# Router logits of two mixture-of-experts layers taken from the centred x, chunk by chunk, inside the layer norm

### What is the reference?

```python
def layer_norm(x, g, b):
    xf = x.astype(jnp.float32)
    mu = jnp.mean(xf, axis=-1, keepdims=True)
    var = jnp.mean(jnp.square(xf - mu), axis=-1, keepdims=True)
    return ((xf - mu) * lax.rsqrt(var + LN_EPS) * g + b).astype(x.dtype)

def hierarchical_moe(x, w_group, w_expert, w13, w2):      # 4 groups of 8 experts, TOP_K = 2
    ...
    group_prob = jax.nn.softmax((xf @ w_group).astype(jnp.float32), axis=-1)
    p_group, group_idx = lax.top_k(group_prob, 1)
    expert_logits = (xf @ w_expert).astype(jnp.float32).reshape(n, N_GROUPS, EXPERTS_PER_GROUP)
    ...

def second_block(...):
    for layer in range(DEPTH):
        ...
        h = layer_norm(ALPHA * h + mix, ln_mix_g[layer], ln_mix_b[layer])
        ffn = hierarchical_moe(h, moe_w_group[layer], moe_w_expert[layer], moe_w13[layer], moe_w2[layer])
        h = layer_norm(ALPHA * h + ffn, ln_ffn_g[layer], ln_ffn_b[layer])
    return h
```

### Which lines change?

The router's products of l0 and l1 move ahead of the end of the layer norm. TensorE takes them from the centred x, one chunk after the other, right behind the sums of squares; the four token tiles have a PSUM bank each. The gain is multiplied into the router's weights, and the bias is folded into one row of 36 constants; VectorE does both earlier, between the output products of the mixer in layer 0. The factor per token is turned into a column by four small products (with a product of ones for the constants), copied by ScalarE, and applied to the logits by VectorE. VectorE's multiplication of chunk k now waits until TensorE has read chunk k. The ten idle products of l0 and l1 go; those of m0 stay.

```diff
-                if stage != "m1":
+                if stage == "m0":
                     idle_products(10, 5)
...
             def experts(m, xsrc):
+                stage, rs_ = {"m0": ("l0", rs2), "m1": ("l1", rs3)}[m]
+                w = router[:, int(m[1])]
+                pe.wait_ge(dve_done, seq.at(f"fold{m}"))
+                for k in range(KD):
+                    pe.wait_ge(dve_done, seq.at(f"{stage}.c{k}"))
+                    for t in range(NT):
+                        mm = pe.matmul(psum[:, LOGIT_BANK[t], 0:36], x[:, k, t * P:(t + 1) * P], w[:, k, :],
+                                       start=(k == 0), stop=(k == KD - 1))
+                    mm.then_inc(pe_done, seq.step(f"{m}.lk{k}"))
+                    if k == 3:
+                        pe.matmul(psum[:, 5, NT:NT + 36], ones, bias_rows[:, int(m[1]), :], start=True, stop=True)
+                        pe.wait_ge(act_done, seq.at(f"{stage}.rs"))
+                        for t in range(NT):
+                            mm = pe.matmul(psum[:, 5, t:t + 1], rs_[0:1, t * P:(t + 1) * P], ones[0:1, 0:1],
+                                           start=True, stop=True)
+                        mm.then_inc(pe_done, seq.step(f"{m}.rc"))
                 meet(f"{m}.route")
-                w = s2("router").rearrange("p (l k c) -> p l k c", l=2, c=36)[:, int(m[1])]
-                for t in range(NT):
-                    for k in range(KD):
-                        mm = pe.matmul(psum[:, 0, t * 36:(t + 1) * 36], x[:, k, t * P:(t + 1) * P], w[:, k, :],
-                                       start=(k == 0), stop=(k == KD - 1))
-                mm.then_inc(pe_done, seq.step(f"{m}.lg"))
...
 ScalarE, layer_norm
                 for k in range(KD):
+                    if k == 4 and stage in ROUTED:
+                        act.wait_ge(pe_done, seq.at(f"{ROUTED[stage]}.rc"))
+                        act.activation(s2("ab")[:, 0:NT + 36], psum[:, 5, 0:NT + 36], ACT.Copy)                             .then_inc(act_done, seq.step(f"{stage}.rc"))
                     act.wait_ge(dve_done, seq.at(f"{stage}.n{k}"))
...
 ScalarE, experts
                 meet(f"{m}.route")
-                act.wait_ge(pe_done, seq.at(f"{m}.lg"))
-                act.activation(lg.rearrange("p t c -> p (t c)"), psum[:, 0, 0:NT * 36], ACT.Copy) \
-                    .then_inc(act_done, seq.step(f"{m}.lgs"))
...
 VectorE, layer_norm
                 for k in range(KD):
+                    if stage in ROUTED:
+                        dve.wait_ge(pe_done, seq.at(f"{ROUTED[stage]}.lk{k}"))
                     dve.tensor_tensor(x[:, k, :], x[:, k, :], rs_, ALU.mult) \
                         .then_inc(dve_done, seq.step(f"{stage}.n{k}"))
...
 VectorE, output products of layer 0 and experts
+            def fold_router(m, which):
+                w, weighed = router[:, int(m[1])], rs2[:, 0:KD * 36].rearrange("p (k c) -> p k c", c=36)
+                step(weighed, w, across(norm_rows[:, 2 * which + 1, :], 36), ALU.mult, op=dve.tensor_tensor)
+                dve.tensor_reduce(bias_rows[:, int(m[1]), :], weighed.rearrange("p k c -> p c k"), AX, ALU.add) \
+                    .then_inc(dve_done, seq.step())
+                dve.wait_ge(dve_done, seq.so_far())
+                step(w, w, across(norm_rows[:, 2 * which, :], 36), ALU.mult, op=dve.tensor_tensor, mark=f"fold{m}")
...
                 add_mix("l0", r, psum[:, WO_BANK[r % 4], :])
+                if r in (2, 3):
+                    fold_router(f"m{r - 2}", 2 * (r - 2))
...
             def experts(m):
+                dve.wait_ge(pe_done, seq.at(f"{m}.lk{KD - 1}"))
+                dve.wait_ge(act_done, seq.at({"m0": "l0.rc", "m1": "l1.rc"}[m]))
+                for t in range(NT):
+                    dve.scalar_tensor_tensor(lg[:, t, :], psum[:, LOGIT_BANK[t], 0:36], rs_column[:, t:t + 1],
+                                             bias_logits, ALU.mult, ALU.add).then_inc(dve_done, seq.step())
                 meet(f"{m}.route")
-                dve.wait_ge(act_done, seq.at(f"{m}.lgs"))
```

More of the change, by code:

```diff
@@ L248, in build @@
         conv = sm("conv").rearrange("p (t c) -> p t c", c=4)
+        router = s2("router").rearrange("p (l k c) -> p l k c", l=2, c=36)
+        norm_rows = s2("ln").rearrange("p (a k) -> p a k", k=KD)
+        bias_rows = s2("conv")[:, 0:72].rearrange("p (l c) -> p l c", c=36)
+        rs_column, bias_logits = s2("ab")[:, 0:NT], s2("ab")[:, NT:NT + 36]
+        LOGIT_BANK = (0, 2, 3, 4)
+        ROUTED = {"l0": "m0", "l1": "m1"}
         ring = sb("ring", [P, R, D])
@@ L1154, in experts @@
             def experts(m, xsrc):
-                meet(f"{m}.route")
-                w = s2("router").rearrange("p (l k c) -> p l k c", l=2, c=36)[:, int(m[1])]
-                for t in range(NT):
-                    for k in range(KD):
-                        mm = pe.matmul(psum[:, 0, t * 36:(t + 1) * 36], x[:, k, t * P:(t + 1) * P], w[:, k, :],
-                                       start=(k == 0), stop=(k == KD - 1))
-                mm.then_inc(pe_done, seq.step(f"{m}.lg"))
+                stage, rs_ = {"m0": ("l0", rs2), "m1": ("l1", rs3)}[m]
[14 more added lines that the diff above has]
+                        mm.then_inc(pe_done, seq.step(f"{m}.rc"))
+                meet(f"{m}.route")
                 for i in range(8):
                     t, half = i // 2, i % 2
+                    if i == 0:
+                        for k in range(4):
+                            pe.wait_ge(act_done, seq.at(f"{stage}.x{k}"))
+                    if i == 1:
+                        pe.wait_ge(act_done, seq.at(f"{stage}.x7"))
                     if i >= 4:
@@ L1631, in layer_norm @@
                 act.activation(rs_, rs_, ACT.Exp, scale=-0.5).then_inc(act_done, seq.step(f"{stage}.rs"))
-                g = s2("ln").rearrange("p (a k) -> p a k", k=KD)
                 for k in range(KD):
+                    if k == 4 and stage in ROUTED:
+                        act.wait_ge(pe_done, seq.at(f"{ROUTED[stage]}.rc"))
+                        act.activation(s2("ab")[:, 0:NT + 36], psum[:, 5, 0:NT + 36], ACT.Copy)                             .then_inc(act_done, seq.step(f"{stage}.rc"))
                     act.wait_ge(dve_done, seq.at(f"{stage}.n{k}"))
-                    act.activation(x[:, k, :], x[:, k, :], ACT.Identity, bias=g[:, 2 * which + 1, k:k + 1],
-                                   scale=g[:, 2 * which, k:k + 1]).then_inc(act_done, seq.step(f"{stage}.x{k}"))
+                    act.activation(x[:, k, :], x[:, k, :], ACT.Identity, bias=norm_rows[:, 2 * which + 1, k:k + 1],
+                                   scale=norm_rows[:, 2 * which, k:k + 1]).then_inc(act_done, seq.step(f"{stage}.x{k}"))
             for k in range(KD):
```

### Where does the old version spend its time?

How to read it: one execution, slowest core, us unless ns; L and a number is a source line. 1 busy time by engine, 2 the same in 40 slices (tenths; PEclk the granted TensorE clock), 3 DMA queues, 4 the chain that set the end, 5 groups by cost and what they waited for, 6 DMA issues and landing times.

```text
span 3570.1 us, 50056 instructions
## 1 busy us (share of the span) xinstructions
PE 3430.0 (96%) x16768; PEld 2675.3 (75%) x16768; DVE 2476.9 (69%) x3679; ACT 1878.0 (53%) x2948; POOL 378.9 (11%) x371
## 2 busy tenths in 40 slices
PE   8999999999999999999899999999999999999998
PEld 6767788787667788777678866888887676678885
DVE  7676577727676577626656447999998446579996
ACT  5666422325566422324532336888887346268884
POOL 0010100001010100001044201111111000011110
PEclk9999999999999999999999999999999999999999
DMA  4211232232111222222200009999998221099994
GB/s 162 77 42 54 81 96 95 89 100 86 67 42 60 78 95 98 89 95 84 77 24 1 19 13 336 358 366 367 360 376 347 89 67 35 39 333 371 391 380 179
DMA packets 161083, 546.09 MB, mean 153 GB/s; under 512 B 28192, under 2 KB 28192, under 8 KB 159776
## 3 DMA queue, kind: packets, MB, share of 16 engines
q1 hardware_dynamic: 141408, 510.37, 39.5%
q0 software_dynamic: 16256, 16.84, 1.4%
q10 hardware_dynamic: 3264, 16.78, 1.2%
HBM read 547.02 MB, written 38.80 MB: 164 GB/s over the span
## 4 chain that ended last, share of the span: by engine, by line
PE 88%; DVE 6%; ACT 3%; issue 1%; DMA 1%; ACTq 0%; POOL 0%; SPq 0%; POOLq 0%; DVEq 0%
PE psum L720 24%; PE psum L722 23%; PE psum L721 23%; PE psum L1022 3%; PE psum L870 2%; PE psum L902 2%; PE psum L1198 1%; PE psum L884 1%; PE psum L794 1%; PE psum L755 1%; DVE arena L2012 1%; PE psum L1204 1%; PE psum L1305 1%; DMA arena<-rows_out_m 1%; ACT highs L1380 1%
## 5 line engine op out<-in xcount | busy, mean ns | idle before, releaser
L2656 DVE TENSOR_TENSOR ew_r<-arena,ehigh_r 128x1024 fp32r<-128x1024 f32 x648 | 750.0, 1219 | 21.4 <-ACT ehigh_r L1842 21.2
L1380 ACT ACTIVATE highs<-ring 128x1024 fp32r<-128x1024 f32 x292 | 308.5, 1057 | 683.3 <-PE psum L722 677.7
L1984 DVE TENSOR_TENSOR ring_rounded<-ring,highs 128x1024 fp32r<-128x1024 f32 x292 | 358.6, 1228 | 427.5 <-ACT highs L1380 427.5
L1842 ACT ACTIVATE ehigh_r<-arena 128x1024 fp32r<-128x1024 f32 x648 | 632.2, 1053 | 29.4 <-DMA arena<-in_moe_w 16.8
L722 PE MATMUL psum<-oab_r,ring_rounded 128*128 128x512 f32 x1424 | 563.3, 396 | 0.0
L720 PE MATMUL psum<-oab_r,highs 128*128 128x512 f32 x1360 | 557.9, 410 | 5.1 <-DVE fm_r L2204 4.3
L721 PE MATMUL psum<-h_r,highs 128*128 128x512 f32 x1232 | 484.7, 393 | 0.0
L720 PE MATMUL psum<-ehigh_r,xT_high_r 128*128 128x512 f32 x864 | 350.2, 405 | 7.7 <-DVE xT_low_r L2660 6.3
L722 PE MATMUL psum<-ehigh_r,xT_low_r 128*128 128x512 f32 x864 | 339.2, 393 | 0.0
L721 PE MATMUL psum<-ew_r,xT_high_r 128*128 128x512 f32 x864 | 337.7, 391 | 0.0
L720 PEld LDWEIGHTS psum<-oab_r,highs 128*128 128x128 f32 x1360 | 255.9, 188 | 91.9 <-issue 33.4
(11 more groups left out here) (368 smaller groups left out, 6261.1 us busy)
## 6 DMA issues: line engine op xcount, KB each, us to landing
arena<-in_moe_w SPq DMA_DIRECT2D x648, 512.0 KB, 6.0
ring<-in_wstream SPq DMA_DIRECT2D x312, 512.0 KB, 3.3
rows_in_m<-arena ACTq DMA_DIRECT2D x4, 2048.0 KB, 9.6
arena<-rows_out_m ACTq DMA_DIRECT2D x8, 1024.0 KB, 7.9
x<-in_xT SPq DMA_DIRECT2D x8, 256.0 KB, 6.4
result<-x SPq DMA_DIRECT2D x8, 256.0 KB, 2.1
const<-in_const SPq DMA_DIRECT2D x1, 1112.5 KB, 8.8
arena<-rows_in_m,arena POOLq DMA_INDIRECT x58, 6.8
```

What stands on the lines that cost most here:

```text
L1380: act.activation(highs[:, r % HIGHS, :], ring[:, r, :], ACT.Copy) \
L1842: act.activation(ehigh_r[p], ew[:, p, :], ACT.Copy).then_inc(expert_cast[mi], 1)
L1984: dve.tensor_tensor(ring_r[:, c % R, :], ring[:, c % R, :], high.bitcast(F32), ALU.subtract).then_inc(weights_split, seq.step(ch="split"))
L2656: TT(ew_r[p], ew[:, p, :], ehigh_r[p].bitcast(F32), ALU.subtract).then_inc(expert_split[mi], 1)
```

### How fast was the old version?

| what | time |
|---|---|
| median of the timed runs | 3576.42 us |
| profiled execution, its own time | 3571.94 us |
| its span | 3570.1 us |
| TensorE matmul busy | 3430.0 us (96%) |
| VectorE busy | 2476.9 us (69%) |
| ScalarE busy | 1878.0 us (53%) |
| GpSimd busy | 378.9 us (11%) |
| router products, both layers (L1160) | 128 records, median 279 ns |

### Did it help?

The edit hardly moved the run time (-0.14%).

Over 20 runs each, the kernel before took 3575.35 us in the median and the changed one 3570.24 us; the ratio is 0.9986, with a 95% interval from 0.998 to 0.9993. So the kernel became faster by about 5 us, clear of its uncertainty, and by less than 0.2%. The profiled execution has a span of 3568.0 us, against 3570.1 before.

A forecast was written before the change was run, and what follows sets the result against it. Between the norm's sums and routing TensorE alone was taken to bound the kernel. Savings of 6.6 and 9.1 us, less 1 to 3 us per layer for the clock, left about 12 us: 3565.0 us, 3560.0 to 3571.0.

The forecast's parts named there:

- the length of the new path: From the layer norm's sums to routing: products, column and constants, last multiplication, gain and bias, logits, together 10.6 us.
- The loss to the clock: Router's products without the idle ones ahead: the low clock comes earlier, stretching them by 1 to 3 us per layer.
- the 12 us of the forecast: Saving left over both layers, from 6.6 us in layer 1 and 9.1 in layer 0, after the deduction for the clock.
- what is won here should move everything behind it: From routing on: routing's end starts the expert loads, so the about 12 us won should carry through to the whole.
- The feared case: TensorE at the low level through routing into the expert products, losing over 16 us: near 3582 us; slower given 0.04.

### Why was the prediction right in its direction and wrong in its size?

The forecast was 3565.0 us, between 3560 and 3571, with 0.84 for a gain of over 0.2%. Measured were 3570.24 us and a gain of 0.14% (0.07 to 0.2%). The time lies in the range, near its upper end; the gain is about half of the one forecast, and stays within 0.2%, for which I had given 0.12. Times "after the sums" are counted from the end of the sums of squares of each layer norm; the lead of a mark is how much earlier after the sums it comes with the change.

**Right: the router's products take the place of products that only filled time, and this is the main cause of the gain.** Before, TensorE ran 8.58 us of idle products after the norm's sums and then the router's products; now it starts the router's products at once. Routing starts 6.66 us earlier in layer 0 (13.18 instead of 19.84 us after the sums) and 3.99 us earlier in layer 1 (13.03 instead of 17.02). Both parts are needed. With the idle products put back into the changed kernel it took 0.45% longer than the kernel before, and with the idle products taken out of the kernel before, and nothing else, that kernel took 0.18% longer: after 7.9 us without work TensorE took the router's products at half clock, in 13.88 us.

**Nearly right: the length of the new path.** I reckoned 10.6 us from the sums to routing at full clock, 8.1 of them for the router's products, and 1 to 3 us more for the clock; 13.2 and 13.0 were measured. The products took 10.3 us (3.50 + 6.79) in layer 0, not 8.1, since TensorE's granted clock fell to 0.52 for their second half; the extra products of column and constants took 1.20 us for an estimated 1. Two errors offset here, which is luck. The 8.1 us came from layer 1 of the kernel before, where the last 2 us of the products ran at a granted clock of 0.50; at full clock all the products would take an estimated 7.0 us, twice the 3.50 us of the first half. The fall of the clock then cost 3.3 and 3.2 us in the second half of the products, more than I had allowed. The loss to the clock was foreseen in kind, and the two layers' 10.65 us at the start of routing stand against the 12 us of the forecast.

**Right: the fold of gain and bias into the router's weights is free.** VectorE does it between the output products of the mixer, in a wait of 2.58 us that shrinks to 1.42; from the first of the mixer's additions to the end of the sums it is 50.77 us with and without it.

**Wrong: the step "what is won here should move everything behind it".** Of the 10.65 us at the start of routing 6.2 are left when VectorE gates the hidden values of the second expert job, 4.00 in layer 0 and 2.19 in layer 1, and the timed gain, 5.0 us with an interval from 2.5 to 7.2, agrees with that. The rest went mainly in three places:

- In layer 1, 1.7 us between routing and the first gather of rows: the lead falls from 3.99 to 2.29 us. In both kernels this gather waits for the last write of the rows to DRAM, on which routing has no say: GpSimd's wait for it ended 37.56 us after the sums before and 35.27 with the change. The numbers of the expert jobs lost their lead too, from 3.99 to 1.96 us: TensorE, still at a granted clock of 0.60, takes 7.57 us for the five idle products within the routing, and the products of the numbers stand behind them; before, these five took 4.56 us at a clock of 1.00. But with the change the numbers were there at 32.71 us, ahead of the writes, so this second loss did not set the gather. Either path by itself would have held the lead near 2 us.
- In layer 0, 1.3 us between the numbers of the expert jobs and the first gather: the lead falls from 6.64 to 5.35 us. The gather reads rows that must first be turned, copied and written to DRAM, and that write (13.56 us) now lands last; before, the numbers did. With the rows written in two halves the gather waited for the numbers again, 2.46 and 2.17 us behind them instead of 3.75 and 3.63, and the kernel took 3564.58 us, 0.28% below the kernel before. That kernel's numbers also came 2.23 and 1.46 us earlier, in layer 0 in part because routing began 1.00 us sooner, ahead of anything that the two halves touch. So only the 2.75 us between numbers and gather, of both layers together, are shown to be the writes'.
- In layer 0, 1.6 us in the second job: the lead falls from 5.60 us at the first expert product to 4.00, as the granted clock in the 5.8 us there is 0.71 and the matmuls start 0.43 us apart, not 0.23; VectorE waits 4.04 us for hidden values where it waited 2.45 before. In layer 1 it waits as long in the kernel before (4.05 us) as in the changed one (4.02), so this may be chance of one execution.

The Trainium skill, in "TensorE: Matmul & The Clock Gate", section "What's actually happening", describes half rate as the default and activity as what releases it; the trace agrees on the two levels, with stretches at 1.00 and at 0.50 to 0.53, but it shows a fall to the lower one while TensorE was at work, busy for 6.85 of 6.90 us. The section "Wait — 56ns, not 53.3ns?" of that page of the Trainium skill puts the starts of 512-column matmuls 427 ns apart at the low level; the 0.43 us measured in the second job agrees.

The main cause of the smaller size is thus that routing is one of two paths to the first gather, ahead of which 1.7 and 1.3 of the 4.5 us lost are found: with the change the gather waits for the writes of the rows in both layers, 36.46 and 36.34 us after the sums with the numbers there at 32.71. The rows' path starts with the same finished x, and in layer 1 it had no slack even before the change, as the numbers were there at 34.67 us and the wait for the writes ended at 37.56. The trace before showed this; I followed one path only. The feared case, in which TensorE's half clock costs more than was won, did not come, but its price shows in a run: with the five idle products within the routing taken out of the changed kernel, TensorE stayed at half clock for the products of the numbers, the second job came 2.4 us later a layer, and the kernel was level with the kernel before (ratio 0.9996, 0.9987 to 1.0005).

Two things stay open. The clock's return was not steered in any run, so how much of the gain from writing the rows in two halves comes again with the same edit isn't settled. And one execution's span differs from the next in unchanged code: the profiled executions before and after were already 2.6 us apart ahead of the first operation that the change touches.

### What carries over to other kernels?

When a stage moves forward, follow every path from it to the next wait that they share, here the routing and the write of the rows, and forecast with the smallest of their leads. Products that nobody reads were worth replacing by useful ones and not worth removing; price the useful ones, and what follows them, at the granted clock that the trace shows for such products, here half for their second part. For gains of a few microseconds, count from a mark just ahead of the change, since spans of single executions differ by as much.

### What did the runs show of the hardware that I had not expected?

- Back-to-back work did not keep TensorE at full clock: with 36-column products and a busy share of 6.85 us in 6.90 the granted clock was 0.52 in the second half of the products. In every kernel with the products chunk by chunk this half ran at 0.50 to 0.61, also with 8.58 us of wide idle products ahead of them (0.50 and 0.53).
- With five idle products taken out of the routing the clock was 0.50 during the products of the numbers (3.66 us instead of 1.73), and 0.76 over the 11.6 us behind them.
- The rows are written by two transfers of 2048 KB, one behind the other, beside the loads of the expert weights. The second landed 13.56 us after its issue in layer 0 and 13.76 in layer 1, at a DMA share of 0.97 and 359 and 361 GB/s in all. In "DMA: Bandwidth & Descriptors", section "Where 436 GB/s comes from", the Trainium skill gives 435 GB/s as the most that the ports carry; the trace stays below that.
